# Moving the second rotation table, the first weights' issue, squares, a power and final scalings of a two-layer trunk

## The edit

1. The GpSimd queue issues the first four pairs of input-weight tiles when the input's first two chunks (semaphore x0_0) have landed; before, it waited for the second two (x0_1). The latent weights are loaded after three more pairs and not after the first four; the two absorb products move from the end of slab 0's first part to after its first K tile.
2. The second rotation table moves from the end of slab 0's projection to slab 1's. It works in other buffers, its positions are loaded later, and waits on its stores move from slab 1's K and query copies to slab 2's rotated keys.
3. In layer 1 the power for a slab's norm moves to the start of the projection of the slab before it.
4. In the wide stage, four squares of slab 1 move ahead into the second output product, the other squares move four chunks ahead, and their sums two steps.
5. At the end of layer 1, six of the final scalings of slab 6 move behind the last slab's embedding steps, and the last slab's scale row gets a buffer of its own (half 0 of RB), so that it waits only for the gate step of slab 6.

```diff
-        one += z(T_CQ) + z(T_CQ + 1) + z(T_CKV) + z(T_GB) + sums + z(T_GB + 1) + row + z(T_GB + 2) + z(T_GB + 3) + absorb
+        one += z(T_CQ) + z(T_CQ + 1) + z(T_CKV) + z(T_GB) + sums + z(T_GB + 1) + row + z(T_GB + 2) + z(T_GB + 3)
-        two = va[0] + va[1] + norm + va[2] + va[3] + k[0] + ltr + k[1] + ...
+        two = va[0] + va[1] + norm + va[2] + va[3] + k[0] + ltr + absorb + k[1] + ...
-            more = {6: ("xrow", l, 1)} if n == 0 else {end - 46: ("xpow", l, n + 1), end - 43: ("xrow", l, n + 1)}
+            more = {6: ("xrow", l, 1)} if n == 0 else {0: ("xpow", l, n + 1), end - 43: ("xrow", l, n + 1)}
-                steps[end - 32 + k][2].append(("rope", 1, k) if k < 11 else ("sin", 1))
+        if (l, n) == (0, 1):
+            for k in range(12):
+                steps[2 * k + 9][2].append(("rope", 1, k) if k < 11 else ("sin", 1))
+            steps[36][2].append(("ropeout", 1))
...
-            put(i, ("hcast", l, 1, c), ("gsq", l, 1, c))
-            put(i + 2, ("gsum", l, 1, c))
+            if c < 4:
+                put(i, ("gsum", l, 1, c), ("hcast", l, 1, c), ("gsq", l, 1, c + 4))
+            else:
+                put(i, ("gsum", l, 1, c), ("hcast", l, 1, c))
-                    put(i + 7 + c2, ("final", l, n, c2))
+                    put(i + (10 + 3 * (c2 // 4) if n == NG - 2 and c2 > 1 else 7 + c2), ("final", l, n, c2))
+            more += {4: [("gsq", l, 1, 0), ("gsq", l, 1, 1)], 5: [("gsq", l, 1, 2)], 6: [("gsq", l, 1, 3)]}.get(c, [])
...
-                    if s[2] > 0:
+                    if s[2] == NG - 1:
+                        ac.wait_ge(*C.at("dwide", "gate", 1, NG - 2, 7))
+                    elif s[2] > 0:
                         ac.wait_ge(*C.at("dwide", "final", 1, s[2] - 1, 7))
-                    ac.act(RB[:, 1, :], PS[BANK[s]], AF.Copy).then_inc(*C.up("arow", *s))
+                    ac.act(RB[:, int(s[2] < NG - 1), :], PS[BANK[s]], AF.Copy).then_inc(*C.up("arow", *s))
...
-                    dv.wait_ge(*(C.at("dpar") if i == 0 else C.at("arope", 0)))
+                    dv.wait_ge(*(C.at("dpar") if i == 0 else C.at("dnorm", 0, 1, 3)))
...
-                    po.wait_ge(*C.at("x0_1", "sq", 0, 0, 2))
+                    po.wait_ge(*C.at("x0_0", "sq", 0, 0, 0))
                     input_weights(0, W1_ORDER[:4])
+                elif kind == "w0":
+                    input_weights(0, W1_ORDER[4:7])
                     latent_weights(0)
-                    input_weights(0, W1_ORDER[4:8])
-                elif kind == "w0":
+                    input_weights(0, W1_ORDER[7:8])
```

More of the change, by code:

```diff
@@ L274, in spend @@
                 self.on_dve(self.dve, 1.2)
-            elif kind in ("krt", "xout"):
+            elif kind in ("krt", "xout", "rope"):
                 self.on_dve(0.0, 0.65)
@@ L419, in project_steps @@
     if start:
-        two = va[0] + va[1] + norm + va[2] + va[3] + k[0] + ltr + k[1] + lq[0] + lq[1] + k[2] + lq[2] + lq[3] + z(T_KR) + krt[0] + krt[1]
+        two = va[0] + va[1] + norm + va[2] + va[3] + k[0] + ltr + absorb + k[1] + lq[0] + lq[1] + k[2] + lq[2] + lq[3] + z(T_KR) + krt[0] + krt[1]
         two += k[3] + lr[0] + q[0] + q[1] + lr[1] + q[2] + q[3] + g[0] + g[1] + g[2] + g[3]
@@ L451, in project_steps @@
                 steps[k + 1][2].append(("rope", 0, k) if k < 11 else ("sin", 0))
-                steps[end - 32 + k][2].append(("rope", 1, k) if k < 11 else ("sin", 1))
             steps[end - 19][2].append(("bload", 0, 0))
             steps[end - 8][2].extend([("bias", 0, 0), ("bload", 0, 1)])
-            steps[end - 1][2].extend([("bias", 0, 1), ("xload", 0, 2), ("ropeout", 0), ("tables", 0, 1), ("ropeout", 1)])
+            steps[end - 1][2].extend([("bias", 0, 1), ("xload", 0, 2), ("ropeout", 0), ("tables", 0, 1), ("positions",)])
+        if (l, n) == (0, 1):
+            for k in range(12):
+                steps[2 * k + 9][2].append(("rope", 1, k) if k < 11 else ("sin", 1))
+            steps[36][2].append(("ropeout", 1))
         for i, (pe, act, s) in put.items():
@@ L1170, in scalar_program @@
                 if kind == "sin":
-                    tab = ONB[:, :] if s[1] == 0 else QB[:, 4096:6144]
+                    tab = ONB[:, :] if s[1] == 0 else CKTf[:, 3072:5120]
+                    ang = MXf[:, 1024:3072] if s[1] == 0 else tab
                     ac.wait_ge(*C.at("drope", s[1], 10))
-                    ac.act(tab.bitcast(F32), MXf[:, 1024:3072].bitcast(F32), AF.Sin).then_inc(*C.up("arope", s[1]))
+                    ac.act(tab.bitcast(F32), ang.bitcast(F32), AF.Sin).then_inc(*C.up("arope", s[1]))
                 elif kind == "bias":
@@ L1240, in scalar_program @@
                     _, l, n, hh = s
-                    if (l, n) == (0, 1):
-                        for k in range(4):
-                            ac.wait_ge(*C.at(f"rope1_{k}", 2))
                     ac.wait_ge(*C.at("plat", *s))
@@ L1296, in rope_angle @@
             def rope_angle(i, k):
-                pos = (MXf[:, 0:1024] if i == 0 else PTB[:, 1024:2048]).bitcast(I32)
-                ang = MXf[:, 1024:3072].bitcast(F32)
-                ki, kf = PTB[:, 0:1024].bitcast(I32), PTB[:, 0:1024].bitcast(F32)
+                pos = (MXf[:, 0:1024] if i == 0 else CKTf[:, 3072:4096]).bitcast(I32)
+                ang = (MXf[:, 1024:3072] if i == 0 else CKTf[:, 3072:5120]).bitcast(F32)
+                turns = PTB[:, 0:1024] if i == 0 else CKT[:, 2, :]
+                ki, kf = turns.bitcast(I32), turns.bitcast(F32)
                 a0, a1 = ang[:, 0:512], ang[:, 512:1024]
@@ L1326, in rope_neg @@
             def rope_neg(i):
-                neg = (MXf[:, 3072:4096] if i == 0 else KA[:, 2048:3072]).bitcast(F32)
-                tab = (ONB[:, :] if i == 0 else QB[:, 4096:6144]).bitcast(F32)
+                neg = (MXf[:, 3072:4096] if i == 0 else CKT[:, 2, :]).bitcast(F32)
+                tab = (ONB[:, :] if i == 0 else CKTf[:, 3072:5120]).bitcast(F32)
                 dv.wait_ge(*C.at("arope", i))
@@ L1432, in vector_program @@
                             dv.wait_ge(*C.at("gmem", "qa", l))
-                        if (l, n) == (0, 1):
-                            for k in range(4):
-                                dv.wait_ge(*C.at(f"rope1_{k}", 2))
                         dv.wait_ge(*C.at("pz", l, n, tile))
@@ L1467, in vector_program @@
                     _, l, n, h0 = s
+                    if (l, n) == (0, 2):
+                        for k in range(4):
+                            dv.wait_ge(*C.at(f"rope1_{k}", 2))
                     dv.wait_ge(*C.at("dproj", l, n, T_KR))
@@ L1575, in vector_program @@
                     dv.wait_ge(*C.at("awide", "fsq", l, n, c))
-                    dv.stt(hc, hc, gfin[:, c:c + 1], RB[:, 1, :], ALU.mult, ALU.mult).then_inc(*C.up("dwide", *s))
+                    dv.stt(hc, hc, gfin[:, c:c + 1], RB[:, int(n < NG - 1), :], ALU.mult, ALU.mult).then_inc(*C.up("dwide", *s))
         def pool_program(h):
@@ L1808, in sync_program @@
                            bass.AP(pos_d.tensor, pos_d[0, 0:1].offset, [[SL, 4], [0, 32], [1, SL]])).then_inc(*C.landed("pos0", 0))
-                    sp.dma(PTB[:, 1024:2048].bitcast(I32),
-                           bass.AP(pos_d.tensor, pos_d[1, 0:1].offset, [[SL, 4], [0, 32], [1, SL]])).then_inc(*C.landed("pos1", 1))
                 elif kind == "sin" and s[1] == 0:
@@ L1817, in sync_program @@
                         sp.dma(CS[q * 32:(q + 1) * 32, 1, :], neg if q % 2 == 0 else tab[:, 0:512]).then_inc(*C.landed("cs1", 0, 0))
+                elif kind == "positions":
+                    sp.wait_ge(*C.at("plat", "absorb", 0, 1))
+                    sp.dma(CKTf[:, 3072:4096].bitcast(I32),
+                           bass.AP(pos_d.tensor, pos_d[1, 0:1].offset, [[SL, 4], [0, 32], [1, SL]])).then_inc(*C.landed("pos1", 1))
                 elif kind == "ropeout":
                     i = s[1]
-                    tab = (ONB[:, :] if i == 0 else QB[:, 4096:6144]).bitcast(F32)
-                    neg = (MXf[:, 3072:4096] if i == 0 else KA[:, 2048:3072]).bitcast(F32)
+                    tab = (ONB[:, :] if i == 0 else CKTf[:, 3072:5120]).bitcast(F32)
+                    neg = (MXf[:, 3072:4096] if i == 0 else CKT[:, 2, :]).bitcast(F32)
                     sp.wait_ge(*C.at("drope", i, "neg"))
```

## What the kernel has to compute

```python
cos, sin = rope_tables(positions, 64)             # position * inverse frequency, then cos and sin
for i in range(2):
    xn = rmsnorm(h, norm_mix[i])
    q_a, k_a, v_a, gate_a, c_q, c_kv, k_rope, gate_b = split_cols(xn @ w_in[i], IN_SIZES)
    o_a = chunked_relpos_attention(q_a, k_a, v_a, rel_bias[i])    # own 64-frame chunk and the 8 before
    o_b = mla_attention(c_q, c_kv, k_rope, g_q[i], w_uq[i], g_kv[i], w_ukv[i], cos, sin)
    h = h + concat([o_a * silu(gate_a), o_b * silu(gate_b)]) @ w_out[i]
    gate = sigmoid(rmsnorm(h, norm_ple[i]) @ w_pg[i] + b_pg[i])
    h = h + (p[i] @ w_pe[i]) * gate
return rmsnorm(h, norm_final)
```

## Where the time went without the edit

| What | Value |
|---|---|
| Time, median of 3 runs | 2004.05 us (2003.12 to 2006.33) |
| Profiled execution, its own time | 2004.15 us |
| Its span, slowest core (core 2) | 2002.6 us |
| Spans of the eight cores | 1987.4 to 2002.6 us |
| TensorE matmul busy | 1896.1 us (95%) |
| VectorE busy | 1255.6 us (63%) |
| ScalarE busy | 1225.6 us (61%) |
| GpSimd busy | 168.8 us (8%) |
| TensorE's share of the chain that ended last | 78% |

### Its profile

The page is one execution under the profiler, slowest core; times in us unless marked ns, Lnnn a source line. Parts: engine busy times, 40 slices in busy tenths (PEclk is TensorE's granted clock), DMA queues, the critical chain, the costliest instruction groups (busy, mean ns, idle before and its releaser), DMA issues.

```text
span 2002.6 us, 36671 instructions; the slowest of 8 cores (1987.4 to 2002.6 us)
## 1 busy us (share of the span) xinstructions
PE 1896.1 (95%) x14267; PEld 1039.5 (52%) x14532; DVE 1255.6 (63%) x2725; ACT 1225.6 (61%) x2333; POOL 168.8 (8%) x416
## 2 busy tenths in 40 slices
PE   4899999999999999999999999999999999999996
PEld 2355565655556564444445555555555556555453
DVE  3676656457665545576776766654676655377868
ACT  2457485855748577666535466576555757676664
POOL 5000000000000000001020000000000000000000
PEclk9999999999999999999999999999999999999998
DMA  9532212122211194748842211121221209445523
GB/s 180 131 101 77 68 50 67 46 66 79 74 51 49 46 244 131 242 134 193 173 136 67 67 45 59 46 58 33 62 64 56 54 11 228 138 133 170 158 75 121
DMA packets 84790, 199.43 MB, mean 100 GB/s; under 512 B 9750, under 2 KB 26890, under 8 KB 82058
## 3 DMA queue, kind: packets, MB, share of 16 engines
q1 hardware_dynamic: 75050, 167.19, 26.1%
q0 software_dynamic: 9568, 29.89, 9.1%
HBM read 172.27 MB, written 52.03 MB: 112 GB/s over the span
## 4 chain that ended last, share of the span: by engine, by line
PE 78%; DVE 9%; ACT 5%; DMA 3%; issue 3%; POOL 1%; POOLq 0%; DVEq 0%; SPq 0%
PE psa L105 77%; ACT sb_pt L112 3%; PE psa L108 1%; DVE sb_sc L116 1%; DMA sb_w<-w_in 1%; ACT sb_sc L112 1%; DVE sb_hb L124 1%; DVE sb_pt L116 1%; DMA rows<-sb_rwo 1%; DVE sb_mx L124 1%; POOL sb_rwc L116 1%; DVE sb_qb L116 1%; DVE sb_qa L127 1%; DMA sb_ckt<-rows 1%; DMA sb_rb<-rows 1%
## 5 line engine op out<-in xcount | busy, mean ns | idle before, releaser
L112 ACT ACTIVATE sb_pt<-psa 128x512 bf16<-128x512 f32 (+3 forms) x1248 | 608.1, 557 | 85.4 <-PE psa L105 75.9
L105 PE MATMUL psa<-sb_hb,sb_w 128*128 128x512 bf16 x2490 | 602.1, 382 | 22.1 <-DVE sb_sg L124 7.0
L105 PEld LDWEIGHTS psa<-sb_hb,sb_w 128*128 128x128 bf16 x2560 | 243.0, 98 | 294.3 <-issue 12.9
L105 PE MATMUL psa<-sb_qb,sb_ckt 128*128 128x512 bf16 (+3 forms) x1224 | 322.5, 346 | 6.3 <-ACT sb_pt L112 1.5
L116 DVE TENSOR_TENSOR sb_pt<-sb_pt,sb_eb 128x256 bf16<-128x256 bf16 (+2 forms) x608 | 176.4, 295 | 138.5 <-ACT sb_pt L112 127.9
L105 PE MATMUL psa<-sb_w,sb_hb 128*128 128x512 bf16 x1011 | 237.3, 379 | 3.8 <-DVE sb_qa L127 1.1
L105 PE MATMUL psa<-sb_ckvt,sb_pt 128*128 128x129 bf16 x2176 | 224.1, 220 | 8.5 <-POOL sb_pt L133 5.1
L105 PEld LDWEIGHTS psa<-sb_ckvt,sb_pt 128*128 128x128 bf16 x2176 | 168.7, 98 | 99.5 <-POOL sb_pt L133 8.1
L105 PE MATMUL psa<-sb_qa,sb_ka 128*128 128x256 bf16 (+3 forms) x855 | 197.3, 296 | 4.6 <-ACT sb_pt L112 2.5
L105 PEld LDWEIGHTS psa<-sb_va,sb_pt 128*128 128x128 bf16 x2240 | 134.9, 98 | 89.8 <-DVE sb_pt L116 18.8
L112 ACT ACTIVATE sb_sc<-psa 128x512 f32<-128x512 f32 x161 | 96.1, 597 | 131.0 <-PE psa L105 126.0
(11 more groups left out here) (164 smaller groups left out, 2494.5 us busy)
## 6 DMA issues: line engine op xcount, KB each, us to landing
sb_xs<-x SPq DMA_DIRECT2D x72, 256.0 KB, 3.6
mixd<-sb_mx SPq DMA_DIRECT2D x128, 128.0 KB, 1.9
sb_xs<-h SPq DMA_DIRECT2D x56, 256.0 KB, 3.5
sb_w<-w_in POOLq DMA_DIRECT2D x24, 512.0 KB, 16.9
sb_rb<-rows SPq DMA_DIRECT2D x38, 256.0 KB, 3.6
sb_w<-mixd SPq DMA_DIRECT2D x8, 1024.0 KB, 9.0
sb_w<-x SPq DMA_DIRECT2D x16, 512.0 KB, 13.4
h<-sb_w SPq DMA_DIRECT2D x16, 512.0 KB, 6.6
```

The source lines that it names most:

```text
L105: return self.place(lambda h: h.matmul(out, lhsT=lhsT, rhs=rhs, start=start, stop=stop, skip_group_check=skip))
L112: return self.place(lambda h: h.activation(out=out, in_=in_, func=func, scale=scale))
```

## On the chip

The kernel needs nearly the same time, 0.25% less.

The changed kernel takes 0.9975 of the time before, with a 95% interval of 0.9965 to 0.9986: about 5 us of 2003 us. In some executions one die of the chip ran at a lower clock; the comparisons and the medians in this document leave these out, and of the changed kernel's profiled execution (2100.72 us) only cores 4 to 7 are read here. The medians are 1998.65 us against 2003.12 us.

A forecast was written before the change was run, and what follows sets the result against it. TensorE was taken to set the time between about 100 and 1980 us, other things before and after; 1 + 1 + 4 - 1.5 + 1 + 0.5 = 6 us of gain gave 1998 us, 8 times in 10 between 1993 and 2003 us.

The forecast's parts named there:

- Squares and powers: In the middle of the kernel, where TensorE is nearly full: moving the squares and the powers gains 0.5 us.
- The first weights issued earlier: At the start, DMA engines already full: issuing two microseconds earlier moves little data forward and gains 1 us.
- absorb out of the way: At the start: taking two absorb products from where TensorE waits for VectorE's 0.70 us copy gains about 1 us.
- The second table's removal from slab 0: From 60 to 100 us: eleven VectorE operations, about 6 us, leave; 4 of TensorE's 8.7 us idle come back.
- The table in slab 1: From about 100 us on: the table's operations return, and the sine between the exponentials may cost 1.5 us.
- The end: Two of slab 6's final scalings (1.32 us) stand ahead of the last statistics; moving them gains 1 us at most.
- The strongest rival: Slab 1: table and sine delay exponentials and copies, score buffers run dry, 10 us or more lost, near 2009 us; slower: 0.06.

## Looking back

### Why the prediction was right in the total and wrong in its terms

The forecast was 1998 us, 6 us of gain, and the measured gain is about 5 us (0.25%, interval 0.14 to 0.35%). The total is right by luck: a gain that the forecast all but left out stood in for gains that it counted at the start and that did not come.

The main cause of the measured gain is the squares of slab 1 in the wide stages, moved ahead of slab 0's sigmoids on ScalarE. With this part alone the kernel takes 0.9973 of the time before (0.9964 to 0.9983), 5.4 us less; with all of the change but this part, 1.0006 (0.9995 to 1.0016). Before, ScalarE idled 9.60 us in layer 1 for slab 0's scale row, which goes out to memory and back, and slab 1's squares stood behind the sigmoid that needed it; TensorE then waited 3.1 us in layer 0 and 3.7 us in layer 1 on core 4, and 5.1 to 6.8 us in both layers together on the four slowest cores. These waits are gone.

Point by point:

- *Squares and powers 0.5 us, since TensorE is nearly full in the middle.* This is the step that failed. Between 200 and 1950 us, in windows of 50 to 600 us, TensorE was 96 to 99% busy before; such a share says nothing of what one wait of 3.7 us is worth, and on a full engine all of it counts. The squares alone measured 5.4 us. The powers were not run alone; by the stretches of layer 1, where nothing else of the change acts, they gave 1.8 us (1.0 us in slab 0 and 0.8 us in the slabs after it).
- *The first weights issued earlier, 1 us; absorb out of the way, 1 us.* Wrong in sign. With both of these and nothing else changed the kernel took 1.0019 of the time before (1.0007 to 1.003). The prediction had seen that the DMA engines are full (their busy share is 0.95 to 1.06 from 10 to 60 us before, core 2); another order of the same loads then doesn't bring the whole amount in sooner. Slab 1's last input landed at 66.1 us in the mean with these two alone and at 65.4 us before, and ScalarE's squares of slab 1's input stand on the chain from there. Where the loss beyond that arises is not shown.
- *The second table's removal from slab 0, 4 us.* The size is near, the mechanism is not. The forecast expected TensorE's idle time back as VectorE's work left. Over all traces slab 0's first mixing product came about 5.4 us earlier where the table was moved, but 4.0 us of this is slab 1's last input landing sooner (61.8 against 65.8 us in the mean) and only 1.4 us is work saved behind it. The moved table's positions, 256 KB, are no longer loaded ahead of the weights, which may be why; no run shows it alone.
- *The table in slab 1, 1.5 us lost.* Mis-sized: the stretch from slab 0's first to slab 1's first mixing product grew by 6.6 us (72.2 to 78.9 us), and was back at 72.2 us on every core with the table put back. Its positions landed late and made up 1.9 us, part of it a fall of TensorE's granted clock to 0.50 (1.2 of 2.4 GHz) for 3.4 us on one core; with them loaded earlier 4.7 us stayed. Of these, about 2 us are shown: VectorE stands 1.9 us for the sine (a function-table load of 1.28 us and the sine of 1.06 us), and TensorE then waits 2.0 us for the attention's output behind it in VectorE's program. TensorE's waits for exponentials add about 0.9 us, a second load of 1.28 us ahead of one of them. The rest goes to the eleven VectorE operations of 0.4 to 0.7 us by argument; no run takes them apart. The loads come in because the sine now stands between exponentials. The Trainium skill, "ScalarE: Activation LUTs", section "Table sets: the hidden batching unit", asks for functions to be grouped by table set; the trace agrees: before, core 4 loads tables at 1.06 and 79.40 us only, with both sines of slab 0 in between and the exponentials behind; in the changed kernel it loads again at 140.34 us before the sine and at 165.46 us before the next exponential.
- *The end, 1 us.* Near: 1.4 us by the stretch from the last sigmoid to the end (18.9 to 17.4 us); it was not run alone.
- *The strongest rival, a slower kernel by 10 us in slab 1.* Slab 1 did lose by the table, two thirds of that size. That the attention's score buffers run dry is not what the trace shows: the longest wait of TensorE that came in is the 2.0 us for VectorE, and its waits for exponentials grew by 0.9 us.

The net effect of the table's move, about 5.4 us gained up to slab 0's first mixing product against 4.7 to 7.7 us lost behind it, is near nothing and its sign is not settled: with the table back the ratio to before was 0.9962 (0.9935 to 0.999) against 0.9975 (0.9965 to 0.9986). The forecast had counted 2.5 us of gain.

### What to carry to other kernels

On an engine that runs its program in order, look for work whose inputs have long been there and that stands behind an operation waiting on a trip through memory; moving it ahead of that wait is worth what the busiest engine waits for it. Read single waits of the busiest engine, not its busy share: waits of up to 4.0 us, hidden in stretches of 96 to 99%, were the gain here. Read them on the slowest cores, which set the time. Before moving work out of a stage that looks idle, see what ends the idleness: up to about 65 us it was the arrival of data. And look at the work's new place for the same trap: there the sine made VectorE stand 1.9 us, with the attention's output behind it.

### What the runs showed of the hardware

The scale row's trip through memory is short in bytes and long in time, and varies. On core 4 in layer 1, before, the store took 3.04 us and the broadcast load 5.70 us; in the changed kernel with the squares at their old places the same two took 1.66 and 4.46 us (chain, core 4):

```profile
1724.79 1.66 DMA rows<-sb_rwo
1726.44 0.02 issue
1726.46 4.46 DMA sb_rb<-rows
```

This fits the spread of the stretch after layer 1's last mixing product: 61.7 to 67.9 us over the cores before, 61.3 to 62.6 us with the squares alone moved, and 61.3 us on each of the four cores of the changed kernel. As the metric is the slowest core, it gains more from this than the mean over the cores: 5.4 us with the squares alone moved, against 4.0 us in the two stretches' means.

A function-table load takes 1283 ns. The Trainium skill, "ScalarE: Activation LUTs", section "What ACT_TABLE_LOAD costs", states the same 1283 ns and a drain of about 1380 ns beside it; no drain shows here: on core 4 the operation before ends at 140.32 us, the load runs from 140.34 to 141.62 us, and the sine begins at 141.63 us.

The load of the positions, 256 KB, took 14.5 us on core 4 in the changed kernel, from its issue at 93.6 us to the VectorE operation that waited for it at 108.1 us. The four input loads of the same size issued right behind it took 10.7 to 12.4 us, while all input loads of that size have a median of 3.8 us on this core. What held them up is not shown.

TensorE's granted clock fell inside slab 1's stretch only where the table was moved. On core 4 of the changed kernel it was 0.50 (1.2 of 2.4 GHz) for 3.4 us, after waits of TensorE of 1.24 and 1.75 us, and the stretch was 81.0 us, against 77.9 to 78.6 us on the three cores at 1.00. With the positions loaded earlier it fell on six of eight cores, later in the stretch (from 135.6 to 141.7 us on), on core 5 right behind TensorE's wait of 2.0 us for the attention's output, and all eight took 76.8 to 77.0 us: there the fall cost nothing that the stretch shows.
